# Stick-breaking attention: the gate product moves from GpSimd to VectorE, its sigmoid stays in PSUM

## The edit

ScalarE's second sigmoid now overwrites the scores in their PSUM bank instead of writing `gate`. VectorE, right after its scan, multiplies that bank by the shifted `keep` and writes the product to `gate`. GpSimd only copies the carry. The waits follow: a score bank is free once the product has been taken (`weighted`) rather than once the sigmoid is done; the product waits for the transposes that still read its slot; `keep` is overwritten only after the carry is copied.

```diff
-            def weigh(n):
+            def carry_out(n):
 
                 T, h = UNITS[n]
                 r, w = rows(n), parts(n)
                 pool.wait_ge(scan_done, n + 1)
                 pool.tensor_copy(m["carry"][0:r, h, 0:w], m["keep"][0:r, n % RING, 0:w, 0]).then_inc(carried, 1)
-                pool.wait_ge(gate_done, n + 1)
-                g = m["gate"][0:r, n % RING, 0:w]
-                pool.tensor_tensor(g, m["keep"][0:r, n % RING, 0:w, 1:TW + 1], g, ALU.mult).then_inc(weighted, 1)
...
                 if n >= RING:
                     act.wait_ge(weighted, n - RING + 1)
+                    act.wait_ge(carried, n - RING + 1)
                 zz = z[n % 2][0:r, 0:w * TW].rearrange("p (b t) -> p b t", b=w)
                 act.activation(m["keep"][0:r, n % RING, 0:w, 0:TW], zz, ACT.Sigmoid, scale=-1.0).then_inc(keep_done, 1)
-                if n >= RING:
-                    act.wait_ge(turned_done, n - RING + 1)
-                act.activation(m["gate"][0:r, n % RING, 0:w], zz, ACT.Sigmoid).then_inc(gate_done, 1)
+                act.activation(zz, zz, ACT.Sigmoid).then_inc(gate_done, 1)
...
+            def weigh(n):
+
+                r, w = rows(n), parts(n)
+                dve.wait_ge(scan_done, n + 1)
+                dve.wait_ge(gate_done, n + 1)
+                if n >= RING:
+                    dve.wait_ge(turned_done, n - RING + 1)
+                zz = z[n % 2][0:r, 0:w * TW].rearrange("p (b t) -> p b t", b=w)
+                dve.tensor_tensor(m["gate"][0:r, n % RING, 0:w], zz, m["keep"][0:r, n % RING, 0:w, 1:TW + 1], ALU.mult).then_inc(weighted, 1)
...
                 if n < NU:
                     scan(n)
+                    weigh(n)
...
                 if n >= 2:
-                    pe.wait_ge(gate_done, n - 1)
+                    pe.wait_ge(weighted, n - 1)
...
                 if g == 0:
-                    pe.wait_ge(gate_done, NU)
+                    pe.wait_ge(weighted, NU)
```

More of the change, by code:

```diff
@@ L743, in _ @@
                 if n < NU:
-                    weigh(n)
+                    carry_out(n)
                 X, i = x_step(n)
```

## The computation

```python
def _stick_breaking_block(qb, k, v, q_start):
    ...
    z = jnp.einsum('bhtd,bhsd->bhts', qb, k).astype(jnp.float32) * (HEAD_DIM ** -0.5)
    ...
    log_1m = jnp.where(mask, jax.nn.log_sigmoid(-z), 0.0)
    tail = lax.cumsum(log_1m, axis=3, reverse=True) - log_1m
    log_a = jax.nn.log_sigmoid(z) + tail
    att = jnp.where(mask, jnp.exp(log_a), 0.0)
    out = jnp.einsum('bhts,bhsd->bhtd', att, v.astype(jnp.float32))
```

## Baseline

| | PE | DVE | ACT | POOL | granted clock |
|---|---|---|---|---|---|
| busy, whole span | 587.5 us (91%) | 444.0 (69%) | 322.9 (50%) | 334.3 (52%) | |
| busy of 180 to 230 us | 45.67 | 38.68 | 24.15 | 23.92 | 0.97 |
| busy of 230 to 280 us | 45.81 | 40.12 | 21.62 | 22.52 | 0.97 |
| busy of 330 to 380 us | 49.57 | 29.97 | 19.80 | 18.57 | 1.00 |

### Its profile

One profiled execution on the slowest core, in us unless ns is written; L12 is line 12 of the kernel. 1 busy time (PEld: TensorE's weight loads), 2 busy tenths in 40 slices (PEclk: granted clock), 3 DMA queues, 4 the chain that ended last, 5 costly groups with the idle time before them and its releaser, 6 DMA issues.

```text
span 642.3 us, 11604 instructions; the slowest of 8 cores (637.5 to 642.3 us)
## 1 busy us (share of the span) xinstructions
PE 587.5 (91%) x4345; PEld 549.6 (86%) x4345; DVE 444.0 (69%) x783; ACT 322.9 (50%) x565; POOL 334.3 (52%) x319
## 2 busy tenths in 40 slices
PE   7896897998999979989889989998999999999995
PEld 6785796897887968968879878798899999999994
DVE  3656678889687786896876659887666776664442
ACT  5644364554544453535443436464666667634440
POOL 5437695665354453553543523946498888810000
PEclk9999798999998998999989999999999999999998
DMA  8999403214022122130220322367287586406511
GB/s 184 229 255 229 100 1 91 50 53 80 15 68 51 34 52 48 44 90 8 59 67 2 90 72 84 114 197 220 96 256 248 175 265 186 135 15 212 184 43 65
DMA packets 33159, 71.74 MB, mean 112 GB/s; under 512 B 5712, under 2 KB 14416, under 8 KB 32976
## 3 DMA queue, kind: packets, MB, share of 16 engines
q1 hardware_dynamic: 33104, 71.00, 39.9%
HBM read 59.04 MB, written 1.05 MB: 94 GB/s over the span
## 4 chain that ended last, share of the span: by engine, by line
PE 53%; DVE 15%; issue 12%; POOL 10%; ACT 5%; DMA 4%; SPq 0%; DVEq 0%; POOLq 0%; ACTq 0%
PE proj L136 7%; PE proj L137 7%; PE proj L138 7%; PE turned L136 5%; PE turned L137 5%; PE turned L138 5%; DVE x_sq L1141 3%; DVE keep L1165 3%; PE z L136 3%; PE z L137 2%; PE turned L1611 2%; PE z L138 2%; DMA w_raw<-in_w_qkv 2%; POOL gate L664 2%; POOL w_raw L670 2%
## 5 line engine op out<-in xcount | busy, mean ns | idle before, releaser
L1165 DVE TENSOR_TENSOR_SCAN keep<-keep 128x257 f32<-128x257 f32 (+1 forms) x135 | 95.3, 745 | 2.5
L664 POOL TENSOR_TENSOR gate<-keep,gate 128x512 f32<-128x512 f32 (+1 forms) x71 | 81.8, 1153 | 0.0
L789 POOL TENSOR_TENSOR up_lo<-up_raw,up_hi 128x1024 fp32r<-128x1024 f32 x28 | 67.9, 2435 | 22.6 <-ACT up_hi L1023 22.3
L136 PE MATMUL proj<-x_hi,wkv_hi 128*128 128x256 f32 x256 | 74.7, 292 | 0.0
L661 POOL COPY carry<-keep 128x2 f32<-128x2 f32 (+1 forms) x71 | 14.3, 201 | 115.6 <-DVE keep L1165 115.5
L865 ACT ACTIVATE keep<-z 128x512 f32<-128x512 f32 (+1 forms) x71 | 40.6, 572 | 65.6 <-PE z L1587 54.8
L137 PE MATMUL proj<-x_lo,wkv_hi 128*128 128x256 f32 x256 | 72.2, 282 | 0.0
L138 PE MATMUL proj<-x_hi,wkv_lo 128*128 128x256 f32 x256 | 72.1, 282 | 0.0
L1629 PE MATMUL y_acc<-att_hi,v_t 128*128 128x256 f32 x128 | 35.2, 297 | 24.0 <-DVE y_sb L1189 15.2
L1171 DVE TENSOR_TENSOR att_lo<-turned,att_hi 128x512 fp32r<-128x512 f32 x64 | 43.0, 672 | 16.6 <-ACT att_hi L875 16.6
L875 ACT ACTIVATE att_hi<-turned 128x512 fp32r<-128x512 f32 x64 | 38.1, 596 | 24.1 <-PE y_acc L1633 14.2
(11 more groups left out here) (326 smaller groups left out, 2043.4 us busy)
## 6 DMA issues: line engine op xcount, KB each, us to landing
up_raw<-in_w_up SPq DMA_DIRECT2D x30, 512.0 KB, 6.3
wd_raw<-in_w_down SPq DMA_DIRECT2D x16, 704.0 KB, 6.1
k_t<-k_tmp SPq DMA_DIRECT2D x64, 128.0 KB, 2.4
x_raw<-in_x_tiles SPq DMA_DIRECT2D x28, 256.0 KB, 3.0
up_raw_more<-in_w_up SPq DMA_DIRECT2D x14, 512.0 KB, 4.8
w_raw<-in_w_qkv SPq DMA_DIRECT2D x24, 256.0 KB, 5.5
wo_raw<-in_w_o SPq DMA_DIRECT2D x8, 512.0 KB, 3.6
w_raw<-in_w_ctx SPq DMA_DIRECT2D x6, 512.0 KB, 7.6
```

What stands on the lines that cost most here:

```text
L136: pe.matmul(out, sh, mh, start=first and i == 0, stop=False)
L664: pool.tensor_tensor(g, m["keep"][0:r, n % RING, 0:w, 1:TW + 1], g, ALU.mult).then_inc(weighted, 1)
L789: pool.tensor_tensor(m["up_lo"][:, i % 4], up_raw(i).rearrange("p (k f) -> p k f", k=KD), m["up_hi"][:, i % 4].bitcast(F32), ALU.subtract) ...
L1165: s = dve.tensor_tensor_scan(back, back, back, 1.0, ALU.mult, ALU.bypass)
```

## Expected

VectorE was taken to run without a gap in steps with sums of squares, TensorE nearly full elsewhere. Per step -1.3 + 0.7 = -0.6 us, 0.45 usable, in 24 steps -11 us, plus some 4: from about 650 to 636 us, range 622 to 656.

## Measured

The changed kernel takes 638.87 us (median of 6 runs, 638.15 to 640.62) against 646.56 us for the kernel before (median of 6, 643.72 to 677.91). It is faster, by about 1%.

The account below looks back on a forecast made before the run.

Parts of the forecast that it names:

- Direction and range: Whole kernel: 636 us, range 622 to 656; faster by over 2% 0.52, within 2% 0.36, slower by over 2% 0.12.
- VectorE's product costs 0.67 us a step: VectorE, between scan and low part of the attention: product priced at 672 ns, adding about 0.67 us to each step's queue.
- The two sums take about 1.2 us instead of 2.5: VectorE's x_sq and x_sum, all operands in SBUF: with GpSimd's product gone, about 1.2 us together instead of 2.5.
- 24 steps give about 0.45 us each, 11 us: Steps that also sum squares: net -0.6 us in each of 24, of which TensorE can use about 0.45: -11 us.
- Some 4 us where transposes waited for the product: Turns that waited for GpSimd's product: some 4 us saved, on top of the 11 us.
- no term for the last key tile: The prediction summed gains in 24 steps with sums of squares and in waiting turns; it gave the last tile no term.
- The start: Time of the kernel before the change, from which the gains were subtracted: about 650 us.
- The strongest way to end slower: VectorE's sums are not freed, so the product lengthens 24 VectorE-bound steps by 0.7 us: +17 us, 668 us.
- A shorter way from scan to transposes (0.7 us): Scan to turn shortens by some 0.7 us, as the carry's copy (0.2 us) and longer product no longer stand between.

Follow-up runs that it names:

- the five other kernels: The changed kernel (638.87 us); on it GpSimd kept busy (664.27), last tile's product back on GpSimd (634.93), product later (627.21); on the kernel before, product cut (622.45).

## Looking back

### Why the prediction was right, and where its sum was off

The main cause of the outcome: taking the product off GpSimd freed VectorE's two sums of squares, which have both inputs in SBUF and had waited out GpSimd's operations. They took 1.23 us and 1.30 us on average between 90 and 330 us before, and 0.81 and 0.43 us after (0.805 + 0.425 = 1.23 us for both), so one and the same step of VectorE went from 4.73 to 3.88 us though it now holds the product. With the product left on VectorE and GpSimd given an operation of the same shape again, x_sum went back to 1.34 us (median) and the kernel from 638.87 to 664.27 us.

- *Direction and range.* The forecast was faster, 636 us with a range of 622 to 656; 638.87 us was measured. That the two are so close is partly luck: the start of the sum was 4.6 us too high and its gain some 8 us too large. The odds were set too high on a gain of over 2%: it is 0.95% (0.66 to 1.24 by the interval).
- *VectorE's product costs 0.67 us a step, as its other 128x512 operation with one operand in PSUM does.* Right: 0.69 us.
- *The two sums take about 1.2 us instead of 2.5.* Right: 0.81 + 0.43 us on average. The first of the two, x_sq, is the one that still meets GpSimd's split, in 6 of 18 steps, 1.36 to 1.48 us there. The reading that the long sums ran beside GpSimd's products holds for x_sq alone: the second, x_sum, ran beside the split that follows the product. GpSimd's timeline of the kernel before, in the step whose sums the prediction priced (start, duration):

```profile
188.53 1.19 POOL L664 TENSOR_TENSOR gate<-keep,gate 128x512 f32<-128x512 f32 x1
189.68 1.37 POOL L623 TENSOR_TENSOR x_lo<-x_raw,x_hi 128x512 fp32r<-128x512 f32 x1
```

There x_sq ended at 190.00, 0.28 us behind the product, and x_sum at 191.34, 0.29 us behind the split.

- *24 steps give about 0.45 us each, 11 us.* Right in sum, but partly by luck: the six key tiles with these steps are 10.6 us shorter, 0.44 us a step. Only 18 of the 24 steps have both sums, so VectorE got back 24.4 us of sums, and paid 24 times 0.69 us for the product: 7.8 us net, where the forecast had 24 times 0.6, 14.4 us. About 1.5 us of the 10.6 go with TensorE's clock in key tile 3 (0.59 from 240 to 244 us on core 0 before), which no longer falls there. The rest was not taken apart; the wait for the product at the head of a tile, the next point, is one candidate.
- *Some 4 us where transposes waited for the product.* About half: 2.1 us in key tile 1, which has no sums. Its head had the chain of the keys' low part (1.27 us) and the product (1.16 us) in GpSimd's list, and behind it projections at half speed. It took 40.4 us before, and 37.7 to 38.3 us in each of the five other kernels, whose transposes did not wait there for a full product on GpSimd, the one with GpSimd kept busy included. Most of the 2.1 us goes with the clock, if a stretch at the lower level is worth here the 1.5 us that it was worth in key tile 4. That the wait makes the clock fall is argued from the order of the two, not shown.
- *The step that failed: no term for the last key tile.* The sum priced the product only in steps with sums, and put it at nothing in all others without giving a reason. In the last tile TensorE waits for VectorE, and the product stood right ahead of additions that free a PSUM bank. That tile grew from 31.8 to 35.5 us (median; up to 38.9 where the clock fell twice), and ate 3.7 of the 12.7 us that the other tiles gained. On core 1, where the clock fell once and the tile grew by 3.0 us, TensorE's waits for VectorE in it grew from 3.6 to 5.0 us; the rest is about what one stretch at the lower clock was worth in this tile (1.4 us). With the product of that tile alone back on GpSimd it took 31.9 us, and the kernel 634.93.
- *The start.* The sum started from about 650 us; the kernel before has a median of 645.4 us in the runs that are compared. The forecast gain was thus 14 us, the measured one about 6.
- *The strongest way to end slower* (sums not freed, 668 us) did not happen, but the kernel with GpSimd kept busy is that case, and took 664.27 us.
- *A shorter way from scan to transposes (0.7 us)* was named as a saving, and brings nothing that the runs show: with the product moved 0.6 us later, behind the low part of the attention, the kernel took 627.21 us, less than the changed kernel.

### What to carry to other kernels

When GpSimd gives up an operation, look first at what the other engines' operations beside it cost: here VectorE took on 47 us and grew by 12, and 24 of the 35 us between came from its own SBUF-to-SBUF sums, which waited less. Before an operation is put into an engine's list, find in each stage what stands right behind it and who waits for that; a later place behind one or two other operations, with the same work, was worth another 10 us or so here. And price a stage in which the busiest engine has little to do by itself: the same product cost that stage 3.0 us on cores where TensorE's clock fell once in it, and up to 7.1 us where it fell twice (1.4 us of it for one fall, by cores of one kernel with and without).

### What the runs showed of the hardware that was not expected

VectorE's additions with both inputs in SBUF that began while a GpSimd operation on SBUF ran ended 0.28 us behind that operation's end (184.97 behind 184.69, 198.65 behind 198.37, 199.98 behind 199.70), whatever their own length: 0.89, 1.30 and 1.38 us for an addition that takes 0.42 alone. The same holds of every sum of squares on VectorE that took over 0.43 us, 40 on each core of the kernel before and 21 on each core of the changed one: 0.28 or 0.29 us each. It is a wait for the end, not a slower rate. The Trainium skill ("SBUF — State Buffer", section "SBUF: two separate sides") says that a VectorE operation with two SBUF inputs and a GpSimd operation that reads SBUF share a pair of ports, that whichever starts first holds it for the whole instruction, and that the other fully blocks. These rows agree, with 0.28 us from the end of GpSimd's operation to the end of VectorE's. The other order agrees as well: on core 4 of the kernel before, the 17 splits of GpSimd that began about 0.32 us before the end of one of VectorE's sums took 1.36 to 1.48 us, and in the changed kernel, where none began so, all 24 on core 2 took 1.19 to 1.31 us.

The granted clock of TensorE fell to its lower level (0.50) in the last tile of the changed kernel on every core, once or twice. In the kernel before it stayed at 1.00 there on every core, though TensorE was busy for only 1.85 of 4 us in one stretch on core 0 (378 to 382 us). The four cores on which it fell once took 34.8 us for that tile, the four on which it fell twice 36.1 to 38.9 us, and all took 31.8 us before.
